# Products down issued two tiles behind the products up in a feed-forward block on Trainium2

## The chip, the core and the metric

The kernel runs on one core of a Trainium2 chip. The metric is the device time of one launch in microseconds. A core has five engines that run their own instruction queues and meet through semaphores: TensorE (PE, the matrix products), VectorE (DVE), ScalarE (ACT), GpSimd (POOL) and SyncE (SP, which here issues nearly all loads).

## What is computed

Two model blocks follow each other on 256 tokens of width 1024, in float32. The first has a mixer and a mixture of 32 experts. The second has two layers; each layer has a feed-forward block, a mixer, an attention over a memory, and another feed-forward block. The change touches the four feed-forward blocks only (ffn1_0, ffn2_0, ffn1_1, ffn2_1). Each is:

```python
def swiglu(h, w1, w3, w2):
    return (jax.nn.silu(h @ w1) * (h @ w3)) @ w2

x = x + 0.5 * swiglu(rmsnorm_2(x, ffn1_norm[l]), ffn1_w1[l], ffn1_w3[l], ffn1_w2[l])
```

Here `h` is 256 x 1024, `w1` and `w3` are 1024 x 2816, and `w2` is 2816 x 1024.

## The kernel before

The 2816 features are cut into 22 tiles of 128, `f` = 0 to 21. A tile has three weight chunks of 128 x 1024 elements: the columns of `w1` and of `w3` (the two products up), and the rows of `w2` (the product down). SyncE loads units of two chunks (1 MB) into a ring of 8 slots, in the order in which the first half of a unit is used; a slot is loaded again when both of its chunks have been rounded.

A float32 product is made of products of rounded parts. So every chunk is split: ScalarE writes the rounded part `chunk_hi` (L1227, in `round_ahead`), then VectorE writes the remainder `chunk_lo` (L1699, in `rest_ahead`). There are 5 chunk buffers. Both engines split chunks strictly in the order of use, up to four chunks ahead of the one that is named in the call, and a buffer is written again only when TensorE has used the chunk five places earlier (`chunk_used`).

TensorE's program for a tile: two products up (L577 and L581, 16 matmuls of 512 and 16 of 256 columns for the two), into one of two pairs of PSUM banks (`loose`, pair `f % 2`); before them it waits until the sums of tile `f - 2` have been read (`up_added`). Then the product down of the tile before, 12 matmuls of 512 columns (L556 to L558), which add up in four other banks over all tiles. Ahead of the first product down it also waits for the row of inverse norms (`rms_row`), which it spreads itself in the middle of tile 1 (L634).

Between up and down a tile goes through a chain: VectorE adds the two halves of the sums (L2228) and multiplies by the row (L2230), ScalarE takes the SiLU (L1519), VectorE multiplies the two (L2232), ScalarE rounds to `hidden_hi` (L1523), VectorE writes the remainder `hidden_lo` (L2234). `hidden_hi` and `hidden_lo` lie in two buffers, `f % 2`, in the room of `mix_T`. ScalarE waits ahead of `hidden_hi` of tile `f` for the end of the product down of tile `f - 2`.

The order of work on ScalarE and VectorE is written out: for a tile, the chunks that `round_ahead` or `rest_ahead` of its two products up ask for, then its chain, then the chunk that the product down of the tile before asks for. At the end of a block VectorE adds the four banks to the residual (L2202, `add_outputs`), first the two of tokens 0 to 127, when `half_fed` says that half of the last product down is done, then the other two. The next stage starts with transposes of the residual on TensorE (L622).

Of the kernel before, what the change touches and what calls it, by code (L numbers as in the profile page):

```python
# [7 lines left out]
F32 = mybir.dt.float32  # L8
# [4 lines left out]
ACT = mybir.ActivationFunctionType  # L13
AX = mybir.AxisListType

P = 128
# [29 lines left out]
D_FF = 2816  # L46
# [11 lines left out]
CHUNK = UNIT // 2  # L58
RING = 8
CHUNKS = 5  # L60
LENT = 3
SLOTS_OF_LOADS = RING + CHUNKS + LENT
AHEAD = CHUNKS - 1

# [145 lines left out]
def swiglu_chunks(w1, w3, w2):  # L210
    n = w1.shape[1] // P
    up = [column_units(w, 0, w.shape[1]) for w in (w1, w3)]
    down = [Unit(w2[at:at + 256, :].rearrange("(t p) n -> p t n", p=P), False) for at in range(0, w1.shape[1], 256)]
    order = []
    for f in range(n):
        order += [(up[0][f // 2], f % 2), (up[1][f // 2], f % 2)]
        if f:
            order.append((down[(f - 1) // 2], (f - 1) % 2))
    return order + [(down[(n - 1) // 2], (n - 1) % 2)]


def expert_loads(w1, w3, w2):
# [53 lines left out]


def up_chunk(base, f, j):
    return base + j if f == 0 else base + 3 * f - 1 + j


def down_chunk(base, f):
    return base + min(3 * f + 4, 3 * (D_FF // P) - 1)


def expert_slot(m, n_chunks):


    place = m % SLOTS_OF_LOADS
    if place < RING or place >= RING + CHUNKS:  # L290
        return place
    return RING + (n_chunks + place - RING) % CHUNKS

# [22 lines left out]
def by_tile(x):  # L316
    return x.rearrange("p (t n) -> p t n", t=TT)
# [15 lines left out]
def build(nc, a, out):  # L333
    with ExitStack() as ctx:
# [18 lines left out]

        arena = sb("arena", P, (RING + CHUNKS) * UNIT)
        arena_at = nc.sbuf_base - (RING + CHUNKS) * UNIT * 4
        slots = [arena[:, i * UNIT:(i + 1) * UNIT] for i in range(RING + CHUNKS)]
# [7 lines left out]
        mix_T = split("mix_T", P, DT, T)  # L364
# [34 lines left out]
        y_banks = [ctx.enter_context(nc.psum_tensor(f"bank_{i}", [P, 512], F32)) for i in range(4)]  # L399
        loose_banks = ctx.enter_context(nc.psum_tensor("loose_banks", [P, 4 * 512], F32))  # L400
        loose = [loose_banks[:, 512 * i:512 * (i + 1)] for i in range(4)]
        mem_tok, mem_T = work, normed
        hidden_split = mix_T[:, 0:2, :]
        work_split = Split(*(by_tile(flat(x[:, :, :])) for x in (mix_T.hi, mix_T.lo)))

        def const(name):
# [20 lines left out]
        base = weights.base  # L427
        S = Signals(lambda name: ctx.enter_context(nc.semaphore(name)))
        M, W = S.mark, S.at
# [124 lines left out]
        def tensor_program(e):  # L554
            def three(out_ap, lhs, rhs, first, last):
                e.matmul(out_ap, lhs.hi, rhs.hi, start=first, stop=False)  # L556
                e.matmul(out_ap, lhs.hi, rhs.lo, start=False, stop=False)  # L557
                return e.matmul(out_ap, lhs.lo, rhs.hi, start=False, stop=last)  # L558
# [496 lines left out]
            def ffn(r):  # L1055
                n0, n_f = base[r], D_FF // P
                norm(r)

                def down(f):
                    n = down_chunk(n0, f)  # L1060
                    e.wait_ge(*W("hidden_lo", r, f))
                    e.wait_ge(*W("chunk_lo", n))
                    for t in range(TT):
                        for half in range(2):
                            last = three(y_banks[2 * t + half][:, :], hidden_split[:, f % 2, t * P:(t + 1) * P],
                                         chunks[n % CHUNKS][:, half * 512:(half + 1) * 512], f == 0, f == n_f - 1)
                        if f == n_f - 1 and t == 0:
                            last.then_inc(*M("half_fed", r))
                    last.then_inc(*M("chunk_used", n))

                for f in range(n_f):
                    if f > 1:
                        e.wait_ge(*W("up_added", r, f - 2))
                    for j in range(2):
                        wide_features(up_chunk(n0, f, j), loose[f % 2 * 2 + j], normed, r if f == j == 0 else None)
                        if f == 1 and j == 0:
                            spread(r, scratch[3] if r == "ffn1_0" else gain_row)
                    if f == 1:
                        e.wait_ge(*W("rms_row", r))
                    if f:  # L1080
                        down(f - 1)
                down(n_f - 1)

            def hgrn_and_pool(layer):
                L, r, n0 = hgrn[layer], f"hgrn_{layer}", base[f"hgrn_{layer}"]
# [128 lines left out]
        def scalar_program(e):  # L1214
            taken, known = [0], [base["ffn1_0"]]

            def round_ahead(n):

                while taken[0] < min(n + CHUNKS, known[0]):
                    c = taken[0]  # L1220
                    load = weights.load_of(c)
                    e.wait_ge(*W(f"slot_loaded_{load % RING}", "dense", load))
                    if base["ffn1_0"] <= c < base["ffn1_0"] + CHUNKS:
                        e.wait_ge(*W("expert_used", *expert_user(last_expert_load(RING + c % CHUNKS))))
                    elif c >= CHUNKS:
                        e.wait_ge(*W("chunk_used", c - CHUNKS))
                    e.activation(chunk_part(c, chunks[c % CHUNKS].hi), chunk_source(c), ACT.Copy).then_inc(  # L1227
                        *M("chunk_hi", c))
                    taken[0] += 1
# [277 lines left out]
            def ffn(r, gain):  # L1507
                n0, n_f = base[r], D_FF // P
                if r == "ffn1_0":
                    joint_norm(r)  # L1510
                else:
                    norm(r, normed, gain)
                for f in range(n_f):
                    for j in range(2):
                        round_ahead(up_chunk(n0, f, j))
                    s = silus[:, f % 4 * T:(f % 4 + 1) * T]
                    h = hidden[:, f % 4 * T:(f % 4 + 1) * T]
                    e.wait_ge(*W("up_scaled", r, f))
                    e.activation(s, scaled_up[f % 2][:, 0:T], ACT.Silu).then_inc(*M("silu", r, f))  # L1519
                    e.wait_ge(*W("hidden", r, f))  # L1520
                    if f > 1:
                        e.wait_ge(*W("chunk_used", down_chunk(n0, f - 2)))
                    e.activation(hidden_split.hi[:, f % 2, :], h, ACT.Copy).then_inc(*M("hidden_hi", r, f))  # L1523
                    if f:
                        round_ahead(down_chunk(n0, f - 1))
                round_ahead(down_chunk(n0, n_f - 1))

            def hgrn_and_pool(layer):
                L, r, n0 = hgrn[layer], f"hgrn_{layer}", base[f"hgrn_{layer}"]
# [160 lines left out]
        def vector_program(e):  # L1690
            taken, known, steps = [0], [base["ffn1_0"]], [0]

            def rest_ahead(n):

                while taken[0] < min(n + CHUNKS, known[0]):
                    c = taken[0]
                    hi, lo = chunk_part(c, chunks[c % CHUNKS].hi), chunk_part(c, chunks[c % CHUNKS].lo)
                    e.wait_ge(*W("chunk_hi", c))
                    e.tensor_tensor(lo, chunk_source(c), hi.bitcast(F32), ALU.subtract).then_inc(*M("chunk_lo", c))  # L1699
                    taken[0] += 1  # L1700
# [511 lines left out]
            def ffn(r, gain):  # L2212
                n0, n_f = base[r], D_FF // P
                if r == "ffn1_0":
                    joint_norm(r)
                else:
                    norm(r, normed, gain)
                    diagonals(r, gain_row)
                for f in range(n_f):
                    for j in range(2):  # L2220
                        rest_ahead(up_chunk(n0, f, j))
                    if f == 0:
                        take_row(r)
                    s, h = silus[:, f % 4 * T:(f % 4 + 1) * T], hidden[:, f % 4 * T:(f % 4 + 1) * T]
                    up = scaled_up[f % 2][:, 0:2 * T]
                    e.wait_ge(*W("chunk_used", up_chunk(n0, f, 1)))
                    parts = loose_banks[:, f % 2 * 1024:(f % 2 + 1) * 1024].rearrange("p (j s t) -> p j t s", s=2, t=T)
                    e.tensor_reduce(tiles(up), parts, AX.X, ALU.add).then_inc(*M("up_added", r, f))  # L2228
                    e.wait_ge(*W("up_added", r, f))
                    e.tensor_tensor(tiles(up), tiles(up), on_pair(row), ALU.mult).then_inc(*M("up_scaled", r, f))  # L2230
                    e.wait_ge(*W("silu", r, f))
                    e.tensor_tensor(h, s, up[:, T:2 * T], ALU.mult).then_inc(*M("hidden", r, f))  # L2232
                    e.wait_ge(*W("hidden_hi", r, f))
                    e.tensor_tensor(hidden_split.lo[:, f % 2, :], h, hidden_split.hi[:, f % 2, :].bitcast(F32),  # L2234
                                    ALU.subtract).then_inc(*M("hidden_lo", r, f))
                    if f:
                        rest_ahead(down_chunk(n0, f - 1))
                add_outputs("fed", (r,), (W("half_fed", r), W("chunk_used", down_chunk(n0, n_f - 1))), 0.5)

            def hgrn_and_pool(layer):  # L2240
# [325 lines left out]
```

## Time and profile before

| | |
|---|---|
| time, median of 3 runs | 1902.27 us (1899.34 to 1902.79) |
| time of the profiled execution | 1902.04 us |
| its span, first to last instruction | 1900.2 us |
| TensorE (PE) busy | 1768.9 us, 93% |
| VectorE (DVE) busy | 1077.7 us, 57% |
| ScalarE (ACT) busy | 769.8 us, 41% |
| ffn1_0, first product up to last product down | 711.6 to 899.6 us of the span |
| ffn2_0, first product up | 1085.5 us |
| ffn1_1, first product up | 1276.3 us |
| ffn2_1, first product up | 1701.7 us |

Times in the rows are microseconds from the start of the span. Matmuls are pipelined: a matmul row lasts some 0.4 us, and in an unbroken stream the next one starts 0.23 us after it (0.12 after one of 256 columns). So a product's time is read from start to start. A row in brackets at the end, such as [2.44 <-issue], says how long the engine had been idle before that instruction, and which instruction of which engine released it as far as the profile can tell; "issue" means that the profile shows no releaser.

### The profile page before, as it was taken

The page shows a single profiled execution, that of the slowest core. Times are in us where ns is not written, and L with a number is a line of the kernel's source. Part 1 is how long each engine was busy: PE and PEld are TensorE (multiplying, and loading weights), DVE is VectorE, ACT ScalarE, POOL GpSimd, SP SyncE. Part 2 cuts the span into 40 slices and gives each one's busy share as a digit, 9 for nine tenths or more (in the row PEclk, how much of TensorE's full clock was granted, in tenths as well). Part 3 has the DMA queues.
Part 4 walks back from the last instruction along what each step waited for, and adds up shares of the span by engine and source line. Part 5 has one row for each costly group of instructions (what it writes and reads, how often), then busy time and mean ns, then how long its engine had stood idle before and what let it go on. Part 6 is the DMA issues. An engine that isn't in the chain of part 4 may idle for free.

```text
span 1900.2 us, 23597 instructions
## 1 busy us (share of the span) xinstructions
PE 1768.9 (93%) x9554; PEld 1346.4 (71%) x9554; DVE 1077.7 (57%) x1461; ACT 769.8 (41%) x1128; POOL 37.5 (2%) x32
## 2 busy tenths in 40 slices
PE   7979999999889879999989999999999989999997
PEld 6867744444334338888978788878888879878886
DVE  5655621201101027777795577777777796457775
ACT  7434511101001025444645544454445645454443
POOL 0100000000000000000020000000000020000000
PEclk9979999999999989999999999999999999999999
DMA  9513699999999995555345255545555345525540
GB/s 337 175 49 110 231 415 421 421 422 421 421 421 420 421 392 183 200 196 181 132 144 196 69 177 198 187 167 178 199 184 177 133 138 174 177 78 180 187 155 33
DMA packets 195550, 432.32 MB, mean 228 GB/s; under 512 B 9952, under 2 KB 136176, under 8 KB 170352
## 3 DMA queue, kind: packets, MB, share of 16 engines
q1 hardware_dynamic: 193248, 423.97, 60.7%
q10 hardware_dynamic: 2192, 6.82, 1.0%
q8 instruction: 77, 1.26, 0.3%
q14 instruction: 33, 0.27, 0.0%
HBM read 427.61 MB, written 3.15 MB: 227 GB/s over the span
## 4 chain that ended last, share of the span: by engine, by line
PE 73%; DMA 12%; DVE 10%; ACT 2%; issue 2%; DVEq 0%; ACTq 0%; SPq 0%
PE loose_banks L577 17%; PE loose_banks L581 9%; PE bank L556 8%; PE bank L558 7%; PE bank L557 7%; DMA arena<-in_expert_w 7%; PE loose_banks L930 6%; DMA lent<-in_expert_w 4%; PE loose_banks L967 3%; PE loose_banks L556 2%; PE loose_banks L558 2%; PE loose_banks L557 2%; DVE chunk_lo L1699 2%; PE loose_banks L651 1%; PE loose_banks L622 1%
## 5 line engine op out<-in xcount | busy, mean ns | idle before, releaser
L1699 DVE TENSOR_TENSOR chunk_lo<-arena,chunk_hi 128x1024 fp32r<-128x1024 f32 x416 | 512.8, 1260 | 163.3 <-ACT chunk_hi L1227 160.6
L577 PE MATMUL loose_banks<-normed_T,chunk_hi 128*128 128x512 f32 x1408 | 495.3, 396 | 4.6 <-DVE normed_T L1742 4.6
L1227 ACT ACTIVATE chunk_hi<-arena 128x1024 fp32r<-128x1024 f32 x416 | 424.4, 1051 | 120.4 <-PE bank L558 63.1
L581 PE MATMUL loose_banks<-normed_T,chunk_lo 128*128 128x256 f32 x1408 | 364.6, 279 | 0.0
L577 PEld LDWEIGHTS loose_banks<-normed_T,chunk_hi 128*128 128x128 f32 x1408 | 257.9, 188 | 55.9 <-issue 5.6
L581 PEld LDWEIGHTS loose_banks<-normed_T,chunk_lo 128*128 128x128 f32 x1408 | 265.3, 188 | 15.9
L556 PE MATMUL bank<-chunk_hi,mix_T_hi 128*128 128x512 f32 x512 | 202.3, 395 | 11.6 <-issue 7.1
L557 PE MATMUL bank<-chunk_lo,mix_T_hi 128*128 128x512 f32 x512 | 199.7, 390 | 0.0
L558 PE MATMUL bank<-chunk_hi,mix_T_lo 128*128 128x512 f32 x512 | 199.6, 390 | 0.0
L1519 ACT ACTIVATE scratch<-scratch 128x256 f32<-128x256 f32 x88 | 36.7, 418 | 322.2 <-DVE scratch L2230 322.2
L2152 DVE TENSOR_TENSOR scratch<-scratch,loose_banks 128x512 f32<-128x512 f32 x16 | 11.0, 688 | 209.7 <-issue 204.0
L930 PE MATMUL loose_banks<-arena,q_T 128*64 128x512 f32 x448 | 116.0, 594 | 9.7 <-DMA arena<-in_expert_w 7.1
L2228 DVE TENSOR_REDUCE scratch<-loose_banks 128x512 f32<-128x1024 f32 x88 | 107.7, 1223 | 27.8 <-PE loose_banks L577 27.7
L556 PEld LDWEIGHTS bank<-chunk_hi,mix_T_hi 128*128 128x128 f32 x512 | 96.5, 189 | 31.2 <-issue 8.2
L558 PEld LDWEIGHTS bank<-chunk_hi,mix_T_lo 128*128 128x128 f32 x512 | 96.4, 188 | 20.7
L557 PEld LDWEIGHTS bank<-chunk_lo,mix_T_hi 128*128 128x128 f32 x512 | 96.6, 189 | 20.0
L967 PE MATMUL loose_banks<-arena,scratch 128*64 128x512 f32 x416 | 99.6, 595 | 10.0 <-issue 10.0
L556 PE MATMUL loose_banks<-normed_T,chunk_hi 128*128 128x256 f32 x320 | 93.5, 292 | 6.7 <-ACT mem_stage L1406 2.8
L930 PE MATMUL loose_banks<-arena,v_tok 128*64 128x512 f32 x384 | 87.1, 594 | 13.3 <-DMA arena<-in_expert_w 13.3
L930 PEld LDWEIGHTS loose_banks<-arena,q_T 128*64 128x64 f32 x448 | 38.3, 137 | 81.0 <-issue 65.8
L2169 DVE SCALAR_TENSOR_TENSOR result_lo<-loose_banks,stats,result_hi 128x512 fp32r<-128x512 f32 x32 | 22.6, 747 | 123.9 <-ACT result_hi L1491 123.9
L557 PE MATMUL loose_banks<-normed_T,chunk_hi 128*128 128x256 f32 x320 | 92.0, 288 | 0.0
(354 smaller groups left out, 2456.0 us busy)
## 6 DMA issues: line engine op xcount, KB each, us to landing
arena<-in_expert_w SPq DMA_DIRECT2D x156, 1024.0 KB, 26.6
arena<-in_ffn_w SPq DMA_DIRECT2D x132, 1024.0 KB, 5.2
arena<-in_w_in SPq DMA_DIRECT2D x32, 1024.0 KB, 7.0
lent<-in_expert_w SPq DMA_DIRECT2D x24, 1024.0 KB, 26.0
arena<-in_xa_wkv SPq DMA_DIRECT2D x16, 1024.0 KB, 5.2
arena<-in_w_out SPq DMA_DIRECT2D x12, 1024.0 KB, 5.0
k_T<-in_expert_w SPq DMA_DIRECT2D x12, 1024.0 KB, 26.9
arena<-in_xa_wq SPq DMA_DIRECT2D x8, 1024.0 KB, 4.8
```

The costliest lines, as they stand in the source:

```text
L556: e.matmul(out_ap, lhs.hi, rhs.hi, start=first, stop=False)
L557: e.matmul(out_ap, lhs.hi, rhs.lo, start=False, stop=False)
L558: return e.matmul(out_ap, lhs.lo, rhs.hi, start=False, stop=last)
L577: return e.matmul(halves, w.hi[:, k, :], src.both[:, k, :, :], start=(k == 0), stop=(k == DT - 1), skip_group_check=True)
L581: return e.matmul(halves[:, 0, :], w.lo[:, k, :], src.hi[:, k, :], start=False, stop=False, skip_group_check=True)
L930: last = e.matmul(bank[i * SLOTS:(i + 1) * SLOTS, :], x_T[k][:, at + i * SLOTS:at + (i + 1) * SLOTS], expert_tile(pair, i, matrix, k), sta ...
L967: last = e.matmul(down_bank(pair, column)[i * SLOTS:(i + 1) * SLOTS, :], hidden_T[:, at:at + SLOTS], expert_tile(pair, i, 2, j)[:, column ...
L1227: e.activation(chunk_part(c, chunks[c % CHUNKS].hi), chunk_source(c), ACT.Copy).then_inc(*M("chunk_hi", c))
L1519: e.activation(s, scaled_up[f % 2][:, 0:T], ACT.Silu).then_inc(*M("silu", r, f))
L1699: e.tensor_tensor(lo, chunk_source(c), hi.bitcast(F32), ALU.subtract).then_inc(*M("chunk_lo", c))
L2169: e.scalar_tensor_tensor(r.lo, down_bank(pair, half)[:, :], slot_gate[pair % 2], r.hi.bitcast(F32), ALU.mult, ALU.subtract).then_inc(*M("r ...
L2228: e.tensor_reduce(tiles(up), parts, AX.X, ALU.add).then_inc(*M("up_added", r, f))
```

## The change

The product down of tile `f` is issued behind the products up of tile `f + 2` rather than `f + 1`. The hidden parts get three buffers in place of two, the wait for the row of inverse norms moves to tile 2, the last two products down follow the last products up, and the order of chunks and loads follows (`swiglu_chunks`, `up_chunk`, `down_chunk`).

```diff
+LAG = 2
+HIDDENS = LAG + 1
@@ swiglu_chunks
-        if f:
-            order.append((down[(f - 1) // 2], (f - 1) % 2))
-    return order + [(down[(n - 1) // 2], (n - 1) % 2)]
+        if f >= LAG:
+            order.append((down[(f - LAG) // 2], (f - LAG) % 2))
+    return order + [(down[f // 2], f % 2) for f in range(n - LAG, n)]
@@
 def up_chunk(base, f, j):
-    return base + j if f == 0 else base + 3 * f - 1 + j
+    return base + 2 * f + max(0, f - LAG) + j
 def down_chunk(base, f):
-    return base + min(3 * f + 4, 3 * (D_FF // P) - 1)
+    n = D_FF // P
+    return base + (3 * f + 2 * LAG + 2 if f + LAG < n else 2 * n + f)
@@
-        hidden_split = mix_T[:, 0:2, :]
+        hidden_split = mix_T[:, 0:HIDDENS, :]
@@ TensorE, ffn
-                    if f == 1:
+                    if f == LAG:
                         e.wait_ge(*W("rms_row", r))
-                    if f:
-                        down(f - 1)
-                down(n_f - 1)
+                    if f >= LAG:
+                        down(f - LAG)
+                for f in range(n_f - LAG, n_f):
+                    down(f)
@@ ScalarE, ffn
-                    if f > 1:
-                        e.wait_ge(*W("chunk_used", down_chunk(n0, f - 2)))
-                    e.activation(hidden_split.hi[:, f % 2, :], h, ACT.Copy).then_inc(*M("hidden_hi", r, f))
-                    if f:
-                        round_ahead(down_chunk(n0, f - 1))
-                round_ahead(down_chunk(n0, n_f - 1))
+                    if f >= HIDDENS:
+                        e.wait_ge(*W("chunk_used", down_chunk(n0, f - HIDDENS)))
+                    e.activation(hidden_split.hi[:, f % HIDDENS, :], h, ACT.Copy).then_inc(*M("hidden_hi", r, f))
+                    if f >= LAG:
+                        round_ahead(down_chunk(n0, f - LAG))
+                for f in range(n_f - LAG, n_f):
+                    round_ahead(down_chunk(n0, f))
@@ VectorE, ffn
-                    if f:
-                        rest_ahead(down_chunk(n0, f - 1))
+                    if f >= LAG:
+                        rest_ahead(down_chunk(n0, f - LAG))
+                rest_ahead(down_chunk(n0, n_f - LAG))
```

In TensorE's and VectorE's code the buffer index `f % 2` of `hidden_split` becomes `f % HIDDENS` as well.

## Rows read from the trace of the kernel before

**Rows 1.** The page: busy time by engine; loads of the feed-forward weights.

```profile
PE 1768.9 (93%) x9554; PEld 1346.4 (71%) x9554; DVE 1077.7 (57%) x1461; ACT 769.8 (41%) x1128; POOL 37.5 (2%) x32
...
arena<-in_ffn_w SPq DMA_DIRECT2D x132, 1024.0 KB, 5.2
```

**Rows 2.** Stretches: length, PE, PEld, DVE, ACT, POOL busy, clock, DMA share, GB/s.

```profile
1098.00:1103.00 5.00, 3.84 (x18) 3.28 (x19) 4.00 (x5) 2.32 (x3) 0.00 (x0) 1.00 0.00 0
...
1330.00:1455.00 125.00, 125.00 (x664) 107.14 (x663) 95.58 (x107) 57.15 (x76) 0.00 (x0) 1.00 0.58 194
```

**Rows 3.** Timeline of TensorE, ffn1_0: last product up of tile 1, first down.

```profile
723.34 0.40 PE L577 MATMUL loose_banks<-normed_T,chunk_hi 128*128 128x512 f32 x1
726.18 0.47 PE L556 MATMUL bank<-chunk_hi,mix_T_hi 128*128 128x512 f32 x1 [2.44 <-issue]
726.49 0.39 PE L557 MATMUL bank<-chunk_lo,mix_T_hi 128*128 128x512 f32 x1
```

**Rows 4.** Timeline of VectorE, start of ffn1_0.

```profile
722.31 1.23 DVE L2228 TENSOR_REDUCE scratch<-loose_banks 128x512 f32<-128x1024 f32 x1
...
725.65 0.43 DVE L2234 TENSOR_TENSOR mix_T_lo<-scratch,mix_T_hi 128x256 fp32r<-128x256 f32 x1 [0.48 <-ACT mix_T_hi L1523]
726.60 2.36 DVE L1699 TENSOR_TENSOR chunk_lo<-arena,chunk_hi 128x1024 fp32r<-128x1024 f32 x2 [0.52 <-ACT chunk_hi L1227]
728.88 1.22 DVE L2228 TENSOR_REDUCE scratch<-loose_banks 128x512 f32<-128x1024 f32 x1
...
733.16 3.50 DVE L1699 TENSOR_TENSOR chunk_lo<-arena,chunk_hi 128x1024 fp32r<-128x1024 f32 x3 [0.52 <-ACT chunk_hi L1227]
736.58 1.22 DVE L2228 TENSOR_REDUCE scratch<-loose_banks 128x512 f32<-128x1024 f32 x1
...
744.27 1.22 DVE L2228 TENSOR_REDUCE scratch<-loose_banks 128x512 f32<-128x1024 f32 x1
```

**Rows 5.** Timelines of TensorE and VectorE, start of ffn2_0, and TensorE in ffn2_1.

```profile
1097.22 0.40 PE L577 MATMUL loose_banks<-normed_T,chunk_hi 128*128 128x512 f32 x1
1099.16 0.47 PE L556 MATMUL bank<-chunk_hi,mix_T_hi 128*128 128x512 f32 x1 [1.54 <-issue]
...
1715.33 0.48 PE L556 MATMUL bank<-chunk_hi,mix_T_hi 128*128 128x512 f32 x1 [1.54 <-issue]
...
1095.29 1.22 DVE L2228 TENSOR_REDUCE scratch<-loose_banks 128x512 f32<-128x1024 f32 x1
...
1098.63 0.43 DVE L2234 TENSOR_TENSOR mix_T_lo<-scratch,mix_T_hi 128x256 fp32r<-128x256 f32 x1 [0.48 <-ACT mix_T_hi L1523]
...
1106.14 3.50 DVE L1699 TENSOR_TENSOR chunk_lo<-arena,chunk_hi 128x1024 fp32r<-128x1024 f32 x3 [0.52 <-ACT chunk_hi L1227]
```

**Rows 6.** Timeline of TensorE, last tiles of ffn1_0, and the last wait of ffn2_1.

```profile
884.23 0.39 PE L556 MATMUL bank<-chunk_hi,mix_T_hi 128*128 128x512 f32 x1
...
886.96 0.39 PE L577 MATMUL loose_banks<-normed_T,chunk_hi 128*128 128x512 f32 x1
...
892.54 0.39 PE L556 MATMUL bank<-chunk_hi,mix_T_hi 128*128 128x512 f32 x1
...
895.04 0.39 PE L558 MATMUL bank<-chunk_hi,mix_T_lo 128*128 128x512 f32 x1
896.57 0.50 PE L556 MATMUL bank<-chunk_hi,mix_T_hi 128*128 128x512 f32 x1 [1.13 <-DVE mix_T_lo L2234]
896.90 0.40 PE L557 MATMUL bank<-chunk_lo,mix_T_hi 128*128 128x512 f32 x1
...
1885.72 0.50 PE L556 MATMUL bank<-chunk_hi,mix_T_hi 128*128 128x512 f32 x1 [1.14 <-DVE mix_T_lo L2234]
```

**Rows 7.** Timelines of VectorE and ScalarE, last tiles of ffn1_0.

```profile
884.43 1.22 DVE L2228 TENSOR_REDUCE scratch<-loose_banks 128x512 f32<-128x1024 f32 x1 [0.40 <-PE loose_banks L577]
...
892.75 1.22 DVE L2228 TENSOR_REDUCE scratch<-loose_banks 128x512 f32<-128x1024 f32 x1 [0.40 <-PE loose_banks L577]
...
896.09 0.43 DVE L2234 TENSOR_TENSOR mix_T_lo<-scratch,mix_T_hi 128x256 fp32r<-128x256 f32 x1 [0.48 <-ACT mix_T_hi L1523]
897.03 1.23 DVE L1699 TENSOR_TENSOR chunk_lo<-arena,chunk_hi 128x1024 fp32r<-128x1024 f32 x1 [0.52 <-ACT chunk_hi L1227]
898.26 2.65 DVE L2202 SCALAR_TENSOR_TENSOR resid<-bank,resid 128x512 f32<-128x512 f32 x4
...
895.96 1.99 ACT L1227 ACTIVATE chunk_hi<-arena 128x1024 fp32r<-128x1024 f32 x2
```

More of the change, by code:

```diff
@@ L1064, in down @@
                         for half in range(2):
-                            last = three(y_banks[2 * t + half][:, :], hidden_split[:, f % 2, t * P:(t + 1) * P],
+                            last = three(y_banks[2 * t + half][:, :], hidden_split[:, f % HIDDENS, t * P:(t + 1) * P],
                                          chunks[n % CHUNKS][:, half * 512:(half + 1) * 512], f == 0, f == n_f - 1)
@@ L2233, in ffn @@
                     e.wait_ge(*W("hidden_hi", r, f))
-                    e.tensor_tensor(hidden_split.lo[:, f % 2, :], h, hidden_split.hi[:, f % 2, :].bitcast(F32),
+                    e.tensor_tensor(hidden_split.lo[:, f % HIDDENS, :], h, hidden_split.hi[:, f % HIDDENS, :].bitcast(F32),
                                     ALU.subtract).then_inc(*M("hidden_lo", r, f))
-                    if f:
-                        rest_ahead(down_chunk(n0, f - 1))
+                    if f >= LAG:
+                        rest_ahead(down_chunk(n0, f - LAG))
+                rest_ahead(down_chunk(n0, n_f - LAG))
                 add_outputs("fed", (r,), (W("half_fed", r), W("chunk_used", down_chunk(n0, n_f - 1))), 0.5)
```

## Prediction

> **What bounds the kernel now.** I read the page's first block, then a table of stretches, then the timelines of TensorE, VectorE and ScalarE at the two ends of a feed-forward block. The four blocks (ffn1_0, ffn2_0, ffn1_1, ffn2_1) are nearly all TensorE: it is busy 93% of the span [rows 1], and in the middle of a block 125.00 of 125.00 us at a granted clock of 1.00, against VectorE's 95.58 and ScalarE's 57.15 [rows 2]. One tile f (the two products up u(f), then one product down) takes 892.54 - 884.23 = 8.31 us: 886.96 - 884.23 = 2.73 for the product down, 892.54 - 886.96 = 5.58 for the two up [rows 6].
>
> Who waits for whom in the middle: the reduction of u(f) on VectorE sits idle 0.40 us until the last matmul of u(f) [rows 7]. So VectorE is ahead there and TensorE never waits. Called the chain of a tile from here on: reduction, scaling, SiLU (ScalarE), product, rounding to hidden_hi (ScalarE), remainder hidden_lo (VectorE). From 892.75 to 896.09 + 0.43 = 896.52 it takes 3.77 us [rows 7]. In the middle the product down of tile f begins 2.73 + 5.58 = 8.31 us after u(f), so the chain has 4.5 us to spare. Lag one is already enough for the 20 tiles in the middle, and lag two can bring nothing there.
>
> It can bring something where TensorE has too little queued behind u(f). At the start of a block d(0) comes right behind u(1): TensorE stands 2.44 us in ffn1_0 and 1.54 in each of the other three, of which ffn2_0 and ffn2_1 are shown [rows 3, 5]. At the end d(21) has only d(20), 2.73 us, to cover a chain of 3.8: 1.13 us in ffn1_0 [rows 6], and 1.14 in each of the others, the last shown [rows 6]. The profile names the releaser of the first waits "issue", but the times say hidden_lo(0): it ends at 725.65 + 0.43 = 726.08 and d(0) begins at 726.18 [rows 3, 4]; in ffn2_0 at 1098.63 + 0.43 = 1099.06 against 1099.16 [rows 5].
>
> **The change part by part.** It adds and removes no compute instruction and no byte: the same 66 chunks per block in another order, a third hidden buffer, and the loads of the w2 units later in SyncE's queue.
>
> *Ends.* After u(21) now come d(19) and d(20), 5.46 us, over a chain of 3.8 and a hand-over of 0.05 to 0.1 at either end: no wait. In the trace the start-to-start step at the wait is 896.57 - 895.04 = 1.53, against 0.227 between running matmuls (2.73/12), so 1.30 goes; the first step after the wait is 0.33 instead of 0.227, another 0.10 [rows 6]. That is 1.40 per block, 5.6 for four.
> What is late next there: VectorE. It now has two chunk remainders between hidden_lo(21) and the addition into the residual, where it had one (897.03, 1.23 us [rows 7]), because two roundings now stand behind hidden_hi(21) that earlier stood before it. Counted from the end of u(21) (E = 892.71 before): hidden_lo at E + 3.81, first rounding on ScalarE from E + 3.25 as before, first remainder E + 4.3 to 5.5, second to 6.7. The first half of d(21) is done at E + 5.27 (start) + 5 x 0.227 + 0.39 (one matmul) = E + 6.8. The addition begins at 6.8, as late after d(21)'s start as it does now (898.26 against 896.57 [rows 6, 7]). It is covered with 0.1 us to spare. Without that cover it costs at most the 1.2 us of one remainder, and in ffn2_1, whose next chunks do not exist, nothing.
>
> *Starts.* d(0) moves behind u(2), so 5.58 us more matmuls cover hidden_lo(0). The step 723.34 to 726.18 is 2.84; without the wait 0.23, so 2.61 goes, and 0.08 from the slow first step (0.31, to 726.49) [rows 3]: 2.69. In ffn2_0: 1099.16 - 1097.22 - 0.23 + 0.08 = 1.79 [rows 5]; the other two are like it.
> What is late next: u(2) needs its bank pair, free when the reduction of u(0) ends: 722.31 + 1.23 = 723.54 [rows 4], just when u(1) ends, so I take 0.05 for the hand-over. In ffn2_0 it ends at 1096.52, a microsecond early [rows 5]. Then the chunks, which ScalarE and VectorE round in the order of use, each as soon as the chunk five earlier is used. Chunks are numbered from c0, the first of the block. New order: c4, c5 = u(2), c6 = d(0), c7, c8 = u(3), c9 = d(1), c10, c11 = u(4), c12 = d(2). VectorE's queue becomes: chain(0), c6, c7, chain(1), c8, c9, chain(2), c10, c11, c12, chain(3). The old one had a third remainder already after chain(1). VectorE is the slow engine here: a chain with three remainders takes 744.27 - 736.58 = 7.69 us, a chain alone 733.16 - 728.88 = 4.28, two remainders 728.88 - 726.60 = 2.28 [rows 4]. So it is not slower than TensorE's 8.31, but it starts late and gains only 0.6 us per tile.
> ffn1_0: TensorE reaches c8 (second half of u(3)) at 723.62 + 5.58 + 2.73 + 2.79 = 734.7; its remainder ends near 733.16 + 1.2 = 734.4: in time. It reaches c10 at 723.62 + 2 x 8.31 = 740.2; c10 is ready at 733.16 + 2.28 + 4.28 + 1.23 = 740.95. A new wait of 0.7, with 0.1 for the restart. The gain of this start is 2.69 - 0.05 - 0.8 = 1.8.
> ffn2_0: c10 is reached at 1097.45 + 16.62 = 1114.07 and ready at 1106.14 + 2.28 + 4.28 + 1.23 = 1113.93 [rows 5]: in time by 0.1. The gain is 1.79, three times.
> Starts together: 1.8 + 5.4 = 7.2. Bounds: from 0, if the waiting only moves to c10, to 8.1 (2.69 + 3 x 1.79), if no new wait comes. I take 7.2, since the rows give the queue instruction by instruction.
>
> *The loads.* Order now: w1, w3, w2 units in turn; after: two pairs of w1/w3 ahead of the first w2, and each w2 unit one tile later. Each unit is still used up over two neighbouring tiles, so every ring slot frees at the same distance. Load 9 and later wait in SyncE's queue behind the halves of the unit eight loads earlier. A unit lands 5.2 us after its issue [rows 1], while eight units are 8/3 x 16.6 = 44 us of work less one tile. The DMA engines stand still (share 0.00) while d(0) of ffn2_0 runs [rows 2]: the ring is full. So reordering costs nothing; without that cover it would be a landing of 5.2 us once per block, 21 us.
>
> *The third hidden buffer.* hidden_hi(f) on ScalarE waits for d(f - 3) instead of d(f - 2). Behind it in ScalarE's queue stand the next three roundings, for which VectorE and then TensorE wait. When hidden_hi(f) comes, d(f - 3) has ended before u(f): no wait, as now. The buffers lie in mix_T, whose own matmuls have ended by then. Cost 0.
>
> *A rule weighed.* At the wait for c10 and at u(2), the trace puts the limit in five chunk buffers and two bank pairs [rows 4]. The Trainium skill, Perfetto Trace Analysis, section Identifying Performance Opportunities, says that a bubble which repeats on the engine that should be saturated can mean that SBUF or PSUM space for the next tile is lacking. By it a third hidden buffer would pay at every tile; the trace disagrees, since no such bubble repeats in the 125 us of [rows 2], and the sum would stay the 12.8 of the two ends.
>
> **The sum.** 5.6 + 7.2 = 12.8 us. The profiled execution took 1902.04 us (span 1900.2 and 1.8 around it), the median of the three runs 1902.27. 1902.04 - 12.8 = 1889.2, and 0.2 for the median: 1889.5.
>
> **The rivals.**
> 1. *The start waits only move* (to c10 or to the bank pair of u(2)): the ends alone pay, 1902.2 - 5.6 = 1896.6. For it: VectorE is already behind, and c10 in ffn2_0 has 0.1 to spare. Against it: VectorE makes up 0.6 per tile. 8%.
> 2. *The ends do not pay*, because the second remainder on VectorE delays the addition by up to 1.2: 1902.2 - 7.2, and 1.4 for ffn2_1, is 1893.6. For it: 0.1 us to spare. Against it: a slip of 0.2 costs only 0.2. 6%.
> 3. *Nothing changes*, 1902: what looks like a wait for hidden_lo is something else ("issue"), and comes again. Against it: the 0.1 us between hidden_lo's end and d(0) in both blocks [rows 3 to 5]. 4%.
> 4. *Slower.* With TensorE nearer to them, VectorE and ScalarE set the pace. The place is the loop of chain and three remainders, 7.69 us against 8.31. It decides when this loop grows by more than 0.62 (say, if a rounding then waits for its chunk to be used). Each 0.15 beyond that, over 84 tiles, is 12.6 us and eats the gain; one remainder of 1.2 more per tile gives (7.69 + 1.2 - 8.31) x 84 = 49 us less 12.8, so 1938. Against it: an earlier TensorE frees chunks earlier, and the steps per tile are unchanged. 5%.
> 5. *Much faster.* Weight loads run only 107.14 of those 125.00 us [rows 2]. If the other 14% were waits for hidden_lo that a busy TensorE hides, 4 x 22 x 8.31 x 0.143 = 105 us could go: 1797. Against it: VectorE waits for TensorE, not the other way. 1%. The Trainium skill, Perfetto Trace Analysis, section Identifying the Most-Contended Engine, calls matmul busy time a bad metric and weight-load busy share the good one; by that the room would be there, by the 0.40 us of [rows 7] it is not.
>
> **How the numbers follow.** The forecast, 1889.5, has 76%; the rivals have 8, 6, 4, 5 and 1%. A measurement of this kernel can tell about 0.2% (3.8 us) from no change: the runs of before lie between 1899.34 and 1902.79. Range: below, 8.1 at the starts in place of 7.2 and 2 us for the runs' spread: 1886.5. Above it takes in rival 2 and rival 1 with some spread: 1897.5. Faster by over 0.2%: 76 + 8 + 6 + 1, less some of rival 1, which lies close to the limit: 0.89. Within 0.2%: 0.06. Slower: 0.05.
>
> **What would show it.** In the profile after: no wait of TensorE ahead of d(0) or d(21) in any block; a wait of about 0.7 us at the first matmul of u(4) in ffn1_0 alone; the tile in the middle still 8.31 us, VectorE's reduction still idle 0.4 us before it; the addition into the residual as long after d(21)'s start as now. Wrong would be: waits of a microsecond at u(3) or u(4) in all blocks (rival 1), a longer gap from d(21) to the next transposes (2), a tile over 8.31 (4) or under it (5).

## The result and the profile after

The changed kernel takes 1890.15 us (median of 6 runs, 1887.82 to 1896.57) against 1902.22 before (6 runs, 1899.34 to 1902.79). The ratio of the two is 0.9944, 95% interval 0.9934 to 0.9954: 12 us less. The forecast was 1889.5.

The profiled execution of the changed kernel took 1889.63 us, with a span of 1887.8. First the page's two lines on the whole, to be read against [rows 1]: TensorE and VectorE do the same work (1767.6 against 1768.9, 1073.1 against 1077.7), in less time. Then two lines of the costliest groups, before and after: the first matmul of each group of three in the products down. TensorE was idle ahead of them for 11.6 us in all before, 7.1 of it ahead of d(0) and the rest ahead of d(21), and for 0.0 after.

```profile
span 1887.8 us, 23593 instructions
...
PE 1767.6 (94%) x9554; PEld 1346.8 (71%) x9554; DVE 1073.1 (57%) x1461; ACT 767.6 (41%) x1128; POOL 37.5 (2%) x32
...
L556 PE MATMUL bank<-chunk_hi,mix_T_hi 128*128 128x512 f32 x512 | 202.3, 395 | 11.6 <-issue 7.1
...
L559 PE MATMUL bank<-chunk_hi,mix_T_hi 128*128 128x512 f32 x512 | 201.2, 393 | 0.0
```

All waits of TensorE from 700 to 905 us, which is ffn1_0 whole: who waited, for whom, us in total, times, longest. The 2.44 us ahead of d(0) and the 1.13 us ahead of d(21) of [rows 3, 6] are gone, and nothing has come in their place: the four waits left belong to the transposes and to the first product of this stage and the next.

```profile
PE loose_banks L625 <- issue: 5.4, 1, 5.4
PE loose_banks L559 <- DVE normed_T L1747: 1.3, 1, 1.3
PE loose_banks L580 <- DVE normed_T L1747: 0.8, 1, 0.8
PE loose_banks L625 <- DVE resid L2207: 0.3, 1, 0.3
```

The timeline of TensorE in ffn1_0: the last matmul of u(2) and the first of d(0); the last of d(1) and the first two of u(4); the last of d(20), the first and the last of d(21), and the transposes of the next stage.

```profile
729.91 0.40 PE L580 MATMUL loose_banks<-normed_T,chunk_hi 128*128 128x512 f32 x1
730.14 0.40 PE L559 MATMUL bank<-chunk_hi,mix_T_hi 128*128 128x512 f32 x1
...
740.97 0.39 PE L561 MATMUL bank<-chunk_hi,mix_T_lo 128*128 128x512 f32 x1
741.21 0.47 PE L580 MATMUL loose_banks<-normed_T,chunk_hi 128*128 128x512 f32 x1
741.51 0.40 PE L584 MATMUL loose_banks<-normed_T,chunk_lo 128*128 128x256 f32 x2
...
893.45 0.39 PE L561 MATMUL bank<-chunk_hi,mix_T_lo 128*128 128x512 f32 x1
893.67 0.39 PE L559 MATMUL bank<-chunk_hi,mix_T_hi 128*128 128x512 f32 x1
...
896.17 0.39 PE L561 MATMUL bank<-chunk_hi,mix_T_lo 128*128 128x512 f32 x1
896.58 1.09 PE L625 MATMUL loose_banks<-constants,resid 128*128 128x128 f32 x8
```

From start to start it is 0.23 us into d(0) and 0.22 into d(21), as in an unbroken stream. Into u(4) it is 0.24, and the step after that 0.30 in place of 0.23: next to no wait and a short restart, not the wait of 0.7 us that was forecast.

The timeline of VectorE at the end of ffn1_0, to be read against [rows 7]: reduction of u(21), hidden_lo(21), now two remainders (2.36 us) where there was one, and the addition. The addition starts 895.23 - 893.67 = 1.56 us after d(21); before it was 898.26 - 896.57 = 1.69. The remainders end at 892.72 + 2.36 = 895.08, 0.15 us ahead of it.

```profile
888.43 1.22 DVE L2233 TENSOR_REDUCE scratch<-loose_banks 128x512 f32<-128x1024 f32 x1 [0.40 <-PE loose_banks L580]
...
891.77 0.42 DVE L2239 TENSOR_TENSOR mix_T_lo<-scratch,mix_T_hi 128x256 fp32r<-128x256 f32 x1 [0.48 <-ACT mix_T_hi L1527]
892.72 2.36 DVE L1704 TENSOR_TENSOR chunk_lo<-arena,chunk_hi 128x1024 fp32r<-128x1024 f32 x2 [0.53 <-ACT chunk_hi L1231]
895.23 2.65 DVE L2207 SCALAR_TENSOR_TENSOR resid<-bank,resid 128x512 f32<-128x512 f32 x4
```

The middle of a block, as in [rows 2]: TensorE has 124.98 of 125.00 us. VectorE sits idle 0.40 us ahead of the reduction of u(21) above, as in [rows 7].

```profile
1330.00:1455.00 125.00, 124.98 (x658) 106.63 (x657) 97.25 (x110) 57.63 (x77) 0.00 (x0) 1.00 0.60 197
```

Whole runs differ by several us from one execution to the next, so the best measure of a step is the length of a block in a trace: from its first matmul up to the first matmul of the next stage, and for ffn2_1 up to the end of the span, which is known to 0.1 us only. There is one trace of each kernel; the two of the changed kernel agree within 0.07 us in every block. The marks of the changed kernel for ffn2_0, ffn1_1 and ffn2_1 (1270.20 - 1082.57 = 187.63, and so on):

```profile
1082.57 0.47 PE L580 MATMUL loose_banks<-normed_T,chunk_hi 128*128 128x512 f32 x1 [1.28 <-DVE normed_T L1747]
...
1270.20 0.47 PE L580 MATMUL loose_banks<-normed_T,chunk_hi 128*128 128x512 f32 x1 [1.28 <-DVE normed_T L1747]
...
1457.82 0.36 PE L559 MATMUL loose_banks<-normed_T,chunk_hi 128*128 128x256 f32 x1 [1.28 <-DVE normed_T L1747]
...
1692.44 0.47 PE L580 MATMUL loose_banks<-normed_T,chunk_hi 128*128 128x512 f32 x1 [1.28 <-DVE normed_T L1747]
```

Lengths in us from the same marks in every trace. A star: the first product up ran at half clock (1.2 GHz), of which more below.

| kernel | ffn1_0 | ffn2_0 | ffn1_1 | ffn2_1 to the end |
|---|---|---|---|---|
| before | 191.70 | 190.79 | 190.78 | 198.50 |
| changed | 189.60* | 187.63 | 187.62 | 195.36 |
| changed, again | 189.67* | 187.65 | 187.62 | 195.29 |
| ends only | 191.78* | 189.92 | 189.90 | 196.99 |
| starts only | 190.97* | 189.04 | 189.06 | 196.73 |
| ends from the middle | 190.24 | 189.38 | 189.37 | 197.00 |
| lag three | 189.50 | 188.60 | 188.60 | 196.36 |
| two buffers | 189.60* | 187.64 | 187.65 | 195.30 |
| one more reduction | 208.99* | 206.27 | 206.12 | 211.28 |
| clock kept | 188.51 | 187.63 | 187.61 | 195.33 |

The changed kernel gains 2.10, 3.16, 3.16 and 3.14 us in its blocks, 11.6 of the 12.4 us by which its span is shorter; the other 0.8 lies in stages that the change doesn't touch (the first product up of ffn1_0 comes 0.92 us earlier, at 710.71 against 711.63).

### The profile page after: what moved, and what is told of

Same layout as the page of the kernel before. It is cut to its first block, busy times and chain, and to the rows that moved or that the text cites. A ratio compares the mean times of both kernels' runs of the same rounds, so it can differ in the third digit from the quotient of the medians.

```text
span 1887.8 us, 23593 instructions
## 1 busy us (share of the span) xinstructions
PE 1767.6 (94%) x9554; PEld 1346.8 (71%) x9554; DVE 1073.1 (57%) x1461; ACT 767.6 (41%) x1128; POOL 37.5 (2%) x32
## 4 chain that ended last, share of the span: by engine, by line
PE 74%; DMA 12%; DVE 10%; ACT 2%; issue 2%; DVEq 0%; SPq 0%; ACTq 0%
PE loose_banks L580 18%; PE loose_banks L584 9%; PE bank L559 8%; PE bank L561 8%; PE bank L560 8%; DMA arena<-in_expert_w 7%; PE loose_banks L933 7%; DMA lent<-in_expert_w 4%; PE loose_banks L970 3%; PE loose_banks L559 3%; PE loose_banks L561 2%; PE loose_banks L560 2%; DVE chunk_lo L1704 2%; PE loose_banks L654 1%; PE loose_banks L625 1%
```

## The experiments

### The changed kernel again

> The changed kernel once more, for a second profile and a narrower interval. Theory (the waits at the two ends of a block go, the tiles in the middle stay at 8.31 us): 1890 us, 12 us under the kernel before, and TensorE without a wait ahead of d(0) and d(21) in all four blocks. If the first product up of ffn1_0 runs at the full clock here, a new wait of about 0.7 us ahead of u(4) in ffn1_0 (chunk c10 late on VectorE); if it runs at half clock as in the first profile of the changed kernel, none. Rival (the start waits only move): waits of a microsecond at u(3) or u(4) in all blocks.

Measured: 1888.4 us (5 runs), ratio 0.9929 (0.9915 to 0.9943). There is no wait ahead of d(0), d(21) or in the middle of a block. The first product up of ffn1_0 ran at half clock here too, and u(4) has no wait, as the theory says for that case. The two rows are from the timeline of TensorE: the first matmul up, at half clock (0.76 us, against 0.47 at the full clock in the same place), and the first of u(4), without a bracket.

```profile
710.90 0.76 PE L580 MATMUL loose_banks<-normed_T,chunk_hi 128*128 128x512 f32 x1 [0.79 <-DVE normed_T L1747]
...
741.47 0.47 PE L580 MATMUL loose_banks<-normed_T,chunk_hi 128*128 128x512 f32 x1
```

### The starts alone

In this experiment and the next three, a list says which products down stand behind u(f), and the order of chunks and loads follows it; there are three hidden buffers (four with lag three). Only the list is shown of each edit.

```diff
+def downs_after(f):
+    n = D_FF // P
+    return [f - 2] if 1 < f < n - 2 else [n - 4, n - 3] if f == n - 2 else [n - 2, n - 1] if f == n - 1 else []
```

> Lag two from the start on, but back to lag one at the end: d(18) and d(19) behind u(20), d(20) and d(21) behind u(21). Theory: 7.2 us at the starts, 1895.0 us, ratio to before 0.996; no wait ahead of d(0), the wait of 1.1 us ahead of d(21) stays in all blocks. Together with the ends alone it adds up to the whole change. Rival (the start waits move to c10 or to the bank pair): 1902 us.

Measured: 1895.95 us (6 runs), ratio 0.9969 (0.9957 to 0.9981): 6.3 us less, where 7.2 was expected. The three blocks without a star are 1.75, 1.72 and 1.77 us shorter than before, against 1.79 in the sum. In ffn1_0, with its first product at half clock, it is 0.73. The wait ahead of d(21) stands in all four; here ffn1_1:

```profile
1458.03 0.50 PE L562 MATMUL bank<-chunk_hi,mix_T_hi 128*128 128x512 f32 x1 [1.14 <-DVE mix_T_lo L2238]
```

So the term of the starts holds by itself in the three blocks that compare, and rival 1 (the start waits only move) falls.

### The ends alone: a miss

```diff
+    return [f - 1] if 0 < f < n - 2 else [n - 3, n - 2, n - 1] if f == n - 1 else []
```

> Lag one from tile 1 to tile 19 as before, and only at the end d(19), d(20) and d(21) behind u(21); three hidden buffers. Theory: the ends pay by themselves, 1.40 us in each block, 5.6 us: 1896.6 us, ratio to before 0.997; the waits ahead of d(0) stay at 2.4 and 1.5 us, that ahead of d(21) is gone. Rival (the second chunk remainder on VectorE delays the addition at the end): 1900.8 us, and a longer step from d(21) to the transposes. Rival (lag two also pays in the middle): less than half of the 12 us here.

Measured: 1899.63 us (11 runs), ratio 0.9987 (0.9978 to 0.9996): 2.6 us, not 5.6. The blocks say where: ffn2_1 gains the 1.5 us, the other two that compare only 0.87 and 0.88. TensorE doesn't wait ahead of d(21), but the transposes of the next stage wait for the residual. The first matmul of d(19) on TensorE, the timeline of VectorE at the end of ffn1_0, and the transposes on TensorE:

```profile
891.35 0.39 PE L562 MATMUL bank<-chunk_hi,mix_T_hi 128*128 128x512 f32 x1
...
892.53 1.22 DVE L2232 TENSOR_REDUCE scratch<-loose_banks 128x512 f32<-128x1024 f32 x1
...
895.87 0.42 DVE L2238 TENSOR_TENSOR mix_T_lo<-scratch,mix_T_hi 128x256 fp32r<-128x256 f32 x1 [0.48 <-ACT mix_T_hi L1528]
896.82 2.36 DVE L1703 TENSOR_TENSOR chunk_lo<-arena,chunk_hi 128x1024 fp32r<-128x1024 f32 x2 [0.53 <-ACT chunk_hi L1232]
899.09 2.48 DVE L2206 SCALAR_TENSOR_TENSOR resid<-bank,resid 128x512 f32<-128x512 f32 x4
...
900.43 2.29 PE L628 MATMUL loose_banks<-constants,resid 128*128 128x128 f32 x16 [0.76 <-DVE resid L2206]
```

In this kernel u(21) follows u(20) with no product down between them, so TensorE came to the end of u(21), where d(19) begins (891.35), 1.2 us sooner than VectorE could begin the reduction (892.53, with no idle ahead of it). The two remainders then end at 896.82 + 2.36 = 899.18, and the addition comes late: it takes 0.5 us of each 1.4. In ffn2_1 there are no next chunks to split, and the 1.4 comes through whole. That is the price that rival 2 named, brought on by where this experiment switched the lag, or by lag two as such. The next experiment tells these apart.

### The ends, with the switch in the middle

```diff
+    return [f - 1] if 0 < f < n // 2 else [] if f in (0, n // 2) else [f - 2] if f < n - 1 else [n - 3, n - 2, n - 1]
```

> Lag one up to tile 10, no product down behind u(11), lag two from tile 12 on, and d(19), d(20), d(21) behind u(21). This is the gain of the ends without the change of lag right at the end: there VectorE came to the reduction of u(21) 2 us late. Theory: VectorE makes up those 2 us within four tiles; no wait of the transposes on the residual beyond the 0.27 us of the changed kernel; each block 1.4 us shorter than before (ffn1_1, first product up to first product of the next stage: 190.78 before, 189.4 here); in all 5.6 us, 1896.6. Rival (lag two at the end itself delays the addition, whatever comes ahead of it): 0.9 us per block, 1898.7, as with the lag changed at the end.

The 2 us by which the expectation has VectorE late is 1.2 in the rows of the ends alone. Measured in the trace: the four blocks are 1.46, 1.41, 1.41 and 1.50 us shorter, against 1.40 in the sum, and the transposes wait for the residual no longer than in the changed kernel. The rows: ffn1_1's first matmul, the transposes behind it, and the first matmul of the next stage (1462.04 - 1272.67 = 189.37).

```profile
1272.67 0.47 PE L583 MATMUL loose_banks<-normed_T,chunk_hi 128*128 128x512 f32 x1 [1.28 <-DVE normed_T L1746]
...
1459.67 1.09 PE L628 MATMUL loose_banks<-constants,resid 128*128 128x128 f32 x8 [0.27 <-DVE resid L2206]
1462.04 0.36 PE L562 MATMUL loose_banks<-normed_T,chunk_hi 128*128 128x256 f32 x1 [1.28 <-DVE normed_T L1746]
```

So lag two at the end pays in full where VectorE has caught up. The timed runs say less: 1899.6 us (11 runs), ratio 0.9981 (0.9972 to 0.9990), 3.3 us less than the 1902.93 of the kernel before beside them, where the trace's blocks sum to 5.8 and 5.6 was expected. The profiled execution was the fastest of them (1895.8). The runs had a mean granted clock of 0.982 in the median against 0.985 for the runs of the kernel before beside them, so half-clock stretches may have cost the rest. That is argued, not shown. The gains of the timed runs of starts and ends, 6.3 and 3.3, add up to 9.6 us and not to the 12 of the change; only the blocks of the traces add up.

### Lag three

```diff
+HIDDENS = 4
...
+    return [f - 3] if 2 < f < n - 1 else [n - 4, n - 3, n - 2, n - 1] if f == n - 1 else []
```

> Products down three tiles behind, four hidden buffers. Theory (VectorE starts late and is the slow engine in the first tiles): no further gain, and new waits. A bank pair late for u(3) in ffn1_0 by 0.9 us, and chunk c12, the first of u(5), late by 0.7 to 0.9 us in all four blocks, since chain(3) now comes ahead of it: 3 to 5 us over the changed kernel, 1893 to 1895 us. Rival (more lag is more cover and costs nothing): 1890 us, no wait in any block. Rival (lag pays at every tile): under 1888 us.

Measured: 1893.19 us (5 runs), ratio 0.9962 (0.9948 to 0.9975). The blocks are 0.97, 0.98 and 1.00 us longer than in the changed kernel. TensorE's waits over the four blocks, and two of them in the timeline, u(3) in ffn1_0 and u(5) in ffn1_1:

```profile
PE loose_banks L583 <- DVE chunk_lo L1703: 2.5, 4, 0.6
...
PE loose_banks L583 <- DVE scratch L2232: 0.7, 1, 0.7
```

```profile
729.47 0.50 PE L583 MATMUL loose_banks<-normed_T,chunk_hi 128*128 128x512 f32 x1 [0.70 <-DVE scratch L2232]
...
1308.05 0.47 PE L583 MATMUL loose_banks<-normed_T,chunk_hi 128*128 128x512 f32 x1 [0.61 <-DVE chunk_lo L1703]
```

Both sorts of wait are on VectorE, as expected: one on the bank pair in ffn1_0 (0.70 us, where 0.9 was expected), one on a chunk in each block (0.6 us, where 0.7 to 0.9 was). A third tile of lag finds no wait left to cover, and costs 1 us per block, since each further tile of lag asks VectorE for two remainders and a chain (6.56 us) in the 5.58 us of two products up.

### Two hidden buffers

```diff
-HIDDENS = LAG + 1
+HIDDENS = LAG
```

> The changed kernel with two hidden buffers instead of three: ScalarE waits ahead of hidden_hi of tile f for d(f - 2), which now runs right behind u(f). Theory: d(f - 2) ends 2.95 us after u(f), and ScalarE comes to hidden_hi 2.93 us after u(f), so it waits 0.1 us at most, off TensorE's path: 1890 us like the changed kernel. Rival (the third buffer carries the gain): 1900 us or more.

Measured: 1892.56 us (6 runs), ratio 0.9941 (0.9926 to 0.9956), as the changed kernel; the blocks agree within 0.06 us. ScalarE's timeline shows 0.49 us of idle between VectorE's product and hidden_hi, as with three buffers. Over the whole trace such waits add up to 42.0 us, the longest 0.7, against 42.3 and 0.5.

```profile
884.26 0.42 ACT L1527 ACTIVATE mix_T_hi<-scratch 128x256 fp32r<-128x256 f32 x1 [0.49 <-DVE scratch L2237]
```

The order carries the gain. The third buffer carries none of it.

### One more reduction per tile

```diff
+                    e.tensor_reduce(tiles(scaled_up[f % 2][:, 2 * T:4 * T]), parts, AX.X, ALU.add)
                     e.tensor_reduce(tiles(up), parts, AX.X, ALU.add).then_inc(*M("up_added", r, f))
```

> The changed kernel with one more reduction of 1.22 us per tile on VectorE, into room that nobody reads. Theory (loop of chain and three remainders 7.69 us against TensorE's 8.31): the loop becomes 8.94 us and sets the pace of every tile, 0.63 us x 84 tiles = 53 us, 1940 to 1950 us, TensorE waiting for chunk remainders in the middle of each block. Rival (VectorE is busy only 77% of a tile, 6.4 us, so 1.22 more fits): 1890 us.

Measured: 1964.96 us (2 runs), ratio 1.0328 (1.0310 to 1.0346), 62 us more than before. The reductions of two neighbouring tiles, TensorE's two largest sorts of new waits over the whole span, and the one ahead of d(21) in ffn2_0:

```profile
800.44 1.22 DVE L2233 TENSOR_REDUCE scratch<-loose_banks 128x512 f32<-128x1024 f32 x1
...
809.27 1.22 DVE L2233 TENSOR_REDUCE scratch<-loose_banks 128x512 f32<-128x1024 f32 x1
```

```profile
PE loose_banks L580 <- DVE chunk_lo L1704: 28.7, 73, 2.0
PE bank L559 <- DVE mix_T_lo L2240: 14.8, 4, 4.0
```

```profile
1302.04 0.50 PE L559 MATMUL bank<-chunk_hi,mix_T_hi 128*128 128x512 f32 x1 [3.98 <-DVE mix_T_lo L2240]
```

The loop of VectorE now takes 809.27 - 800.44 = 8.83 us, over TensorE's 8.31, and most tiles wait for a chunk's remainder (73 waits in the 4 x 22 tiles): the pace passes to VectorE, though it is busy only about four fifths of the time. A block grows by 18.6 us (206.27 - 187.63). The expectation, 13 us a block, was short by what it left out. In ffn2_0, 17 tiles take 0.52 us more each, 8.8 in all. The two tiles ahead of them take 3.1 more, with waits of 0.59 and 1.96 us. At the end d(21) begins 4.7 us later after d(19) than in the changed kernel, most of it the wait above, since VectorE now also ends late. And d(21) and the hand-over to the transposes take 1.5 us more, since the granted clock is 0.50 from 1303.2 to 1306.4, behind that wait. The rest, half a microsecond, lies at the start and in the transposes.

### The clock kept up ahead of ffn1_0

```diff
             experts()
+            for _ in range(5):
+                e.matmul(loose[3][:, :], ident, constants[:, 0:512], start=True, stop=True)
             extra_blocks()
```

> The changed kernel with five dead products of 512 columns on TensorE behind the experts, where it stands 5.3 us ahead of the transposes of ffn1_0; their result is overwritten. Theory: the granted clock of 706 to 716 us is then 1.00 instead of 0.50 to 0.56, the 16 transposes take 2.0 us instead of 3.67, the first product up 2.8 instead of 4.7, and with the first products at full clock the predicted wait of 0.7 us ahead of u(4) appears in ffn1_0. Less that wait, some 2 to 3 us under the changed kernel: 1887 us. Rival (the dead products come too late or hold back the transposes): 1890 us or more. Rival on the wait (VectorE is not late for c10): first products at full clock and no wait at u(4).

Measured: 1888.17 us (5 runs), ratio 0.9927 (0.9914 to 0.9941). That is no different from the changed kernel (0.9944 and 0.9929), so the total tells nothing on the saving. In the profiled execution the clock fell too: it was 0.50 from 704.6 to 708.1 us, during the experts' last products, which followed a wait of 2.40 us. It was back at 1.00 when the dead products began (708.11) and stayed there. The transposes took 1.91 us in place of 3.67. They began right behind the dead products, 2.70 us after the addition into the residual started (709.70 to 712.40), against 2.38 in the changed kernel (703.87 to 706.25), so the dead products held them back by some 0.3 us. That the dead products kept the clock up is not shown: in the traces of before, of the ends from the middle and of lag three the first product up ran at the full clock without them.

What the trace does show is ffn1_0 of the changed order with its first products at the full clock. Clock and busy times from 711 to 716, VectorE's remainders of c10 to c12, and TensorE at the end of d(1) and the start of u(4):

```profile
711.00:716.00 5.00, 3.58 (x21) 2.48 (x20) 2.82 (x8) 4.55 (x11) 0.00 (x0) 1.00 1.06 348
```

```profile
743.82 3.50 DVE L1706 TENSOR_TENSOR chunk_lo<-arena,chunk_hi 128x1024 fp32r<-128x1024 f32 x3 [0.53 <-ACT chunk_hi L1233]
```

```profile
744.19 0.39 PE L561 MATMUL bank<-chunk_hi,mix_T_lo 128*128 128x512 f32 x1
745.18 0.47 PE L580 MATMUL loose_banks<-normed_T,chunk_hi 128*128 128x512 f32 x1 [0.61 <-DVE chunk_lo L1706]
745.49 0.40 PE L584 MATMUL loose_banks<-normed_T,chunk_lo 128*128 128x256 f32 x2
```

The wait at u(4) is there: start to start 745.18 - 744.19 = 0.99 in place of 0.23, so 0.76 us, for the remainder of c10. The next step takes 0.31 in place of 0.23. The block takes 188.51, 3.19 less than before at the same clock.

## Why the prediction was right, point by point

- *What bounds the block.* Right. TensorE sets the pace in the middle before and after, and one more reduction shows the margin: VectorE's loop, 7.69 us against 8.31, has room for 0.6 us and not for 1.2.
- *The ends, 1.40 per block.* Right: 1.41 to 1.50 by themselves when the switch lies in the middle. That is by the blocks of one trace; the timed runs of that kernel gained less than its blocks, and why stays open. The cover of 0.1 us for VectorE's second remainder was as thin as said (0.15 in the trace). It holds in the changed kernel and broke in the ends alone, for 0.5 us a block.
- *The starts, 1.79 in three blocks.* Right: 1.72 to 1.77 alone; and starts and ends add up, 1.75 + 1.41 = 3.16 in ffn2_0, where the changed kernel gains 3.16. That the profile's "issue" ahead of d(0) was hidden_lo(0) is borne out, since moving d(0) behind u(2) removed the wait whole.
- *The start of ffn1_0, 1.8.* The mechanism is right, with a wait of 0.76 and a restart of 0.08 against 0.7 and 0.1, and the block gains 3.19 against 3.2, but only at the full clock. In the profile of the change that wait wasn't seen, and the block gained 2.10. The step that was left out is the clock of the first product up: it ran at half clock there and at the full clock in the profile of before. It cost 1.9 us: the stretch from the start of u(0) to the end of u(1) took 13.85 us (730.14 less the 5.58 of u(2), less 710.71) against 11.94 (723.34 + 0.23 - 711.63). TensorE then comes to u(4) late enough for c10, and the loss of 0.8 falls away: 2.69 + 1.40 - 0.1 (for the small steps at u(2) and u(4)) - 1.9 = 2.1.
- *The total.* In the profiles 12.4 us of span against 12.8 is closer than the terms were. The blocks gave 11.6, since ffn1_0 fell 1.1 short, and 0.8 came from stages ahead of ffn1_0 that differ from one execution to the next; that this filled most of the gap is luck.
- *Loads, third buffer: 0.* Right for both. In the trace of the changed kernel no wait of TensorE, VectorE or ScalarE in the four blocks is put down to a load, and two buffers do as well as three. The Trainium skill, Perfetto Trace Analysis, section Identifying Performance Opportunities, says that a bubble which repeats can mean that SBUF or PSUM space is lacking. The forecast says that the trace disagrees with this; rather, the rule's condition isn't met in the middle of a block, where no bubble repeats, and a buffer fewer cost nothing there (187.64 against 187.63).
- *The rivals.* 1 falls by the starts alone. 2 is real as a mechanism and isn't at work in the change. 3 falls with the waits. 4 is a real mechanism: the added reduction lengthens VectorE's loop beyond TensorE's tile, and VectorE then sets the pace. The change stays below that point. 5 (waits hidden in a busy TensorE) falls: its weight loads still run 106.63 of 125 us and the tile still takes 8.31 (in ffn2_0 d(18) begins at 1249.81 and d(19) at 1258.12).

## What to carry to other kernels

In this kernel a deeper software pipeline (more tiles between a product up and the product down that uses it) paid only where the trace showed the consumer's wait, twice per block at the seams, and not in the middle where the engine already ran without a gap. So its worth was summed as seams times their waits. The helper engine that feeds the pipeline must be followed through the first tiles instruction by instruction, since every further tile of lag asks it for more work early; one tile of lag too many cost 1 us per block here. VectorE, busy three quarters of the time, was still only 0.6 us from setting the pace, because its loop, with the hand-overs to ScalarE, is longer than its busy time.

## What the runs showed of the hardware

The granted clock of TensorE differs from one execution to the next at the same place of the program. Ahead of ffn1_0 TensorE waits 2.40 us, runs the experts' last products, waits some 5 us, and runs the 16 transposes. In the profile of before the clock was 0.50 from 701 to 711, from within the experts' products up to the end of the transposes. In that of the change it fell later, within the long wait, and was 0.50 from 705.2 to 715.4. So from 711 to 716 us, where the first product up of ffn1_0 runs, it was 0.99 in the profile of before (first line) and 0.56 in that of the change (second line), whose program for TensorE is the same up to there:

```profile
711.00:716.00 5.00, 4.37 (x24) 3.70 (x25) 4.60 (x10) 3.62 (x8) 0.00 (x0) 0.99 1.06 368
```

```profile
711.00:716.00 5.00, 5.00 (x18) 4.24 (x18) 4.39 (x7) 3.53 (x8) 0.00 (x0) 0.56 1.05 370
```

It is worth 1.9 us in this one place. Over whole runs of the changed kernel a lower clock goes with a longer time: 1896.57 and 1894.12 us at a mean granted clock of 0.979 and 0.980, the lowest of the six, and 1887.82 us at 0.986, the highest. The Trainium skill, TensorE: Matmul & The Clock Gate, section What's actually happening, puts it as "the default state is throttled, and activity releases the throttle". These traces agree as far as they go: 0.50 behind waits, and 1.00 in the 125 us in the middle of a block, where TensorE never stands. The profile of before shows one thing more: the clock fell at 700.8, where the steps from start to start go from 0.23 to 0.42 us, though TensorE had begun to work again at 699.61.
